# Hybrid mixer layer: transposes as DMA transposes on the SP queue, weights by casting DMAs from GpSimd, first two tiles interleaved, two PSUM banks for the GLA output

## The edit

Every TensorE transpose becomes a DMA transpose from SBUF to SBUF that SP issues among its loads and stores; the PSUM bank for transposes and the ScalarE copies out of it go. That bank becomes a second one for GLA's output. Weights are loaded by GpSimd with DMAs that cast float32 to bf16 straight into place, from a host layout with 8 KB in a row; the norm's gains move from the weights into the normalisation (a second operand on VectorE). Only four pieces of `w_out` still pass through staging. The programs of tiles 0 and 1 are written out jointly, and the order in the loop from tile 2 on is changed on each engine (SP's is shown below).

```diff
-BIG, SMALL, OB, TB = (0, 1, 2, 3), (4, 5), (6,), (7,)
+BIG, SMALL, OB = (0, 1, 2, 3), (4, 5), (6, 7)
...
-    nc = bass.Bass("TRN2", target_bir_lowering=False)
+    nc = bass.Bass("TRN2", target_bir_lowering=False, dynamic_dma_scratch_size=8192)
...
             def rows_in(t, j):
-                e.wait_ge(*released(("tr", t, j)))
+                e.wait_ge(t_x[j], 16 * (t + 1))
...
-                e.wait_ge(*released(("pt", t, NSUB - 1)))
+                for j in range(NSUB):
+                    e.wait_ge(t_p[j], 16 * (t + 1))
...
-            def tr(t, j):
-                b = begin(("tr", t, j), TB)
-                e.wait_ge(d_hb, NSUB * t + j + 1)
-                for c in range(8):
-                    m = e.transpose(out=PTB[:, c * 128:(c + 1) * 128], in_=HB[:, c * 128:(c + 1) * 128], identity=IDB[:, :])
-                m.then_inc(full[b], 1)
...
-            def ht(t, j):
-                b, n = slot["tr", t, j]
-                e.wait_ge(full[b], n)
-                kv_weights_read(e, t - 1)
-                e.activation(out=HT[t % 2][:, :, j * 128:(j + 1) * 128], in_=PTB[:, :].rearrange("p (c t) -> p c t", c=8), func=AF.Copy).then_inc(free[b], 1)
...
-                e.tensor_scalar(out=HB[:, :], in0=XL[i % 3][:, :], scalar1=SS[:, 4 * k + 2:4 * k + 3], scalar2=None, op0=ALU.mult).then_inc(d_hb, 1)
+                e.scalar_tensor_tensor(out=HB[j][:, :], in0=XL[i % 3][:, :], scalar=SS[:, 4 * k + 2:4 * k + 3], in1=XGB[:, :], op0=ALU.mult, op1=ALU.mult).then_inc(d_hb, 1)
...
+            def load_kv(i):
+                e.dma_start(out=W2[:, 8 + 4 * i:12 + 4 * i, :], in_=wkv_d[512 * i:512 * (i + 1), :].rearrange("(c p) n -> p c n", p=128)).then_inc(ld_kv, 16)
+
+            def load_w1(g, h):
+                e.dma_start(out=W1[:, g, 4 * h:4 * h + 4, :], in_=win_d[:, g * 4096 + h * 2048:g * 4096 + (h + 1) * 2048].rearrange("p (c n) -> p c n", c=4)).then_inc(ld_w1[g], 16)
+
+            def load_wo(i):
+                if i == 3:
+                    kv_weights_read(e)
+                e.dma_start(out=W2[:, 4 * i:4 * i + 4, :], in_=wout_d[i * 512:(i + 1) * 512, :].rearrange("(c p) n -> p c n", p=128)).then_inc(ld_wo, 16)
...
+            def tr(t, j):
+                e.wait_ge(d_hb, NSUB * t + j + 1)
+                if t > 1 and j == 0:
+                    for b, n in rows_read(t - 2):
+                        e.wait_ge(full[b], n)
+                e.dma_start(out=HT[t % 2][:, :, j * 128:(j + 1) * 128], in_=HB[j][:, :], transpose=True).then_inc(t_x[j], 16)
...
+            def ptr(t, j):
+                e.wait_ge(d_nrm, NSUB * t + j + 1)
+                if t:
+                    for hp in range(2):
+                        e.wait_ge(*filled(("pv", t - 1, hp)))
                 else:
+                    kv_weights_read(e)
+                e.dma_start(out=PT[:, :, j * 128:(j + 1) * 128], in_=PR[:, :, :].rearrange("p h m -> p (h m)"), transpose=True).then_inc(t_p[j], 16)
+
+            def ktr(t):
+                e.wait_ge(*released(("k", t)))
+                if t:
+                    for j in range(NSUB):
+                        e.wait_ge(*filled(("kv", t - 1, j)))
+                e.dma_start(out=KTK[:, :, :], in_=KD[:, :, :].rearrange("p k t -> p (k t)"), transpose=True).then_inc(t_k, 16)
+
+            def ytr(t, j):
+                e.wait_ge(*released(("o", t, j)))
+                sg_slots_free(e, t)
+                e.dma_start(out=SG[:, 8:12, j * 128:(j + 1) * 128], in_=YG[:, :], transpose=True).then_inc(t_y[j], 16)
...
+            for t in range(2, NT):
                 load_x(("O", t - 1, 0))
+                ptr(t, 0)
                 load_x(("O", t - 1, 1))
                 if t + 1 < NT:
                     load_x(("A", t + 1, 0))
                 store(t - 1, 0)
                 if t + 1 < NT:
                     load_x(("A", t + 1, 1))
+                ktr(t)
+                if t + 1 < NT:
+                    tr(t + 1, 0)
+                ptr(t, 1)
+                ytr(t, 0)
+                if t + 1 < NT:
+                    tr(t + 1, 1)
                 store(t - 1, 1)
+                ytr(t, 1)
```

More of the change, by code:

```diff
@@ L54, in sem @@
             return es.enter_context(nc.semaphore(name))
-        W1 = sb("W1", [128, 8, INW - 16], BF16)
-        with contextlib.ExitStack() as ses:
-            STG = [ses.enter_context(nc.sbuf_tensor("stg%d" % i, [128, 2048], F32)) for i in range(4)]
+        W1 = sb("W1", [128, 9, 8, 512], BF16)
         W2 = sb("W2", [128, 16, D], BF16)
@@ L194, in converted, with w1 @@
-        def converted(k):
-            return {"d": d_cw, "a": a_cw, "p": p_cw}[CONV[k]], CONV[0:k + 1].count(CONV[k])
+        GROUP = {"u0": 0, "u1": 1, "qk": 2, "v": 3, "xq": 4, "g0": 5, "g1": 6, "gt": 7, "gx": 8}
         def weights_in(e, t, grp):
             if t == 0:
-                for k, piece in enumerate(PIECES):
-                    if piece[0] == grp:
-                        e.wait_ge(*converted(k))
+                e.wait_ge(ld_w1[GROUP[grp]], 32)
+        def w1(dc, col, width):
+            return W1[:, col // 512, dc, col % 512:col % 512 + width]
@@ L212, in w2_loaded @@
         def w2_loaded(k):
-            return ld_w2[W2_PLACE[k]], 16 * (W2_PLACE[0:k + 1].count(W2_PLACE[k]))
+            return ld_w2[k % 2], 16 * (k // 2 - 3)
         def w2_converted(k):
[L216 to L233, removed]
+            return (a_w2 if k % 2 else d_w2), k // 2 - 3
+        def rows_read(t):
+            keys = [("u", t, p) for p in range(4)] + [("g", t, p) for p in (0, 1, 2, 3, 6, 7)] + [("xq", t, 0), ("xq", t, 1), ("q", t), ("k", t), ("glr", t)]
+            keys += [(w, t, j) for w in ("v", "gt") for j in range(NSUB)]
+            last = {}
+            for key in keys:
+                b, n = slot[key]
+                last[b] = max(n, last.get(b, 0))
+            return last.items()
@@ L407, in gla_kv @@
                     kc, hh = h // 2, h % 2
[L408 to L416, removed]
-            def tr(t, j):
-                b = begin(("tr", t, j), TB)
-                e.wait_ge(d_hb, NSUB * t + j + 1)
-                for c in range(8):
-                    m = e.transpose(out=PTB[:, c * 128:(c + 1) * 128], in_=HB[:, c * 128:(c + 1) * 128], identity=IDB[:, :])
+                    m = e.matmul(out=PB[b][hh * 64:(hh + 1) * 64, kc * 128:(kc + 1) * 128], lhsT=KTK[:, 2 * kc + j, hh * 64:(hh + 1) * 64], rhs=VT[j][:, h * 128:(h + 1) * 128], start=True, stop=True)
                 m.then_inc(full[b], 1)
@@ L427, in out @@
                 if t == 0 and j == 0 and nh == 0:
-                    for k in range(16):
-                        if W2_CONV[k] not in W2_CONV[k + 1:]:
-                            e.wait_ge(*w2_converted(k))
+                    e.wait_ge(ld_wo, 48)
+                    e.wait_ge(*w2_converted(10))
+                    e.wait_ge(*w2_converted(11))
                 first = j == 0 and nh == 0
@@ L436, in out @@
                     if first and fc == 8:
-                        e.wait_ge(*released(("yt", t, NSUB - 1)))
+                        for jj in range(NSUB):
+                            e.wait_ge(t_y[jj], 16 * (t + 1))
                     if first and fc in (0, 2, 4, 6):
@@ L457, in out_l @@
                     m.then_inc(full[b], 1)
[L459 to L464, removed]
             def mem_k(hp):
                 b = begin(("mk", hp), BIG)
-                weights_in(e, 0, "kv")
+                e.wait_ge(ld_kv, 32)
                 for mc in range(2):
-                    e.wait_ge(*released(("mt", mc)))
+                    e.wait_ge(t_mt[mc], 16)
                 for hh in range(2):
                     for dc in range(8):
-                        w, r = wkv(dc)
-                        m = e.matmul(out=PB[b][:, hh * MEM:(hh + 1) * MEM], lhsT=w[:, r + hp, hh * 128:(hh + 1) * 128], rhs=PT[:, dc, :], start=(dc == 0), stop=(dc == 7))
+                        w = 256 * hp + 128 * hh
+                        m = e.matmul(out=PB[b][:, hh * MEM:(hh + 1) * MEM], lhsT=wkv(dc)[:, w:w + 128], rhs=PT[:, dc, :], start=(dc == 0), stop=(dc == 7))
                 m.then_inc(full[b], 1)
@@ L515, in pe_program @@
+            lg(0, 5)
+            gla_kv(0, 0)
+            xq(1, 0)
+            tok(("v", 0, 1), 0, 1, O_V)
+            lg(0, 6)
+            lg(0, 7)
             scores(0, 1, 0)
-            ktr(0)
+            logits(1)
+            gla_kv(0, 1)
+            xq(1, 1)
             scores(0, 1, 1)
-            gla_o(0, 0)
-            gla_kv(0, 0)
+            gate(0, 6)
+            gate(0, 7)
             tok(("gt", 0, 0), 0, 0, O_GATE + 1024)
-            tok(("gt", 0, 1), 0, 1, O_GATE + 1024)
@@ L535, in pe_program @@
+            pair(("q", 1), 1, O_Q)
+            gla_o(0, 1)
+            lg(1, 2)
+            tok(("v", 1, 1), 1, 1, O_V)
+            pair(("k", 1), 1, O_K)
             gate(0, 2)
-            ytr(0, 1)
             gate(0, 3)
-            tr(1, 1)
-            pvals(0, 1)
-            gla_kv(0, 1)
-            for t in range(1, NT):
```

(377 more changed lines are left out.)

545 lines of the change are left out of this document (200 added, 345 removed).

## The program it belongs to

```python
h = rms_norm(x, norm_g)                              # x: [8, 4096, 1024] float32
proj = h @ w_in                                      # 1024 x 4624
u_lru, q_gla, k_gla, v_gla, g_lr, q_xa, gate = split(proj, [1024, 256, 256, 512, 16, 512, 2048])
u = causal_depthwise_conv(u_lru, conv_w, conv_b)     # width 4
y_lru = rg_lru(u, w_a, b_a, w_i, b_i, lam)           # a linear recurrence along the sequence
y_gla = gla(q_gla, k_gla, v_gla, g_lr, ...)          # 4 heads, chunked, RMSNorm by head
mem_n = rms_norm(mem, mem_norm_g)                    # 256 memory tokens
y_xa = memory_cross_attention(q_xa, mem_n, w_mem_kv) # 4 heads, softmax
y = concatenate([y_lru, y_gla, y_xa]) * silu(gate)   # width 2048
return rms_norm(x + y @ w_out, final_norm_g)
```

## Baseline

| what | value |
|---|---|
| time, median of 3 (range) | 1011.09 us (1010.68 to 1012.34) |
| profiled execution, its own time | 1015.56 us |
| its span (slowest of 8 cores; all 1003.0 to 1013.9) | 1013.9 us |
| TensorE busy | 915.8 us (90%) |
| VectorE / ScalarE / GpSimd busy | 776.4 / 752.0 / 602.7 us |
| chain that ended last: TensorE's share | 60% |

### One profiled run, no edit

The page is one execution under the profiler, slowest core; times in us unless marked ns, Lnnn a source line. Parts: engine busy times, 40 slices in busy tenths (PEclk is TensorE's granted clock), DMA queues, the critical chain, the costliest instruction groups (busy, mean ns, idle before and its releaser), DMA issues.

```text
span 1013.9 us, 24593 instructions; the slowest of 8 cores (1003.0 to 1013.9 us)
## 1 busy us (share of the span) xinstructions
PE 915.8 (90%) x7104; PEld 625.4 (62%) x7104; DVE 776.4 (77%) x1356; ACT 752.0 (74%) x1465; POOL 602.7 (59%) x874
## 2 busy tenths in 40 slices
PE   0396889999999999999999999999999999999985
PEld 0264656757575775757576675757576675757562
DVE  2547487787969788796969788796968779796975
ACT  3458786969687786959778686959778696968764
POOL 1462265574838567583848667483847657483853
PEclk9797979999999999999999999999999999999998
DMA  8989651202020121202011121203011120202002
GB/s 249 304 249 295 213 198 49 84 36 92 1 99 29 42 85 43 85 22 105 2 68 59 43 84 43 85 1 125 2 56 72 43 85 24 104 1 88 19 24 103
DMA packets 29041, 86.44 MB, mean 85 GB/s; under 512 B 3440, under 2 KB 3696, under 8 KB 28912
## 3 DMA queue, kind: packets, MB, share of 16 engines
q1 hardware_dynamic: 28912, 84.86, 24.5%
HBM read 68.08 MB, written 16.78 MB: 84 GB/s over the span
## 4 chain that ended last, share of the span: by engine, by line
PE 60%; DVE 10%; issue 8%; ACT 7%; DMA 7%; POOL 6%; SPq 1%; DVEq 0%; ACTq 0%; POOLq 0%
PE pb L263 26%; PE pb L440 17%; PE pb L282 7%; DMA stg<-w_in 5%; DVE Lm L1034 4%; DVE Lm L1028 3%; DMA xl<-w_out 2%; PE pb L324 2%; POOL SG L1433 2%; POOL OS L1407 1%; ACT ht L638 1%; PE pb L333 1%; ACT SG L645 1%; PE pb L334 1%; DVE OS L1122 1%
## 5 line engine op out<-in xcount | busy, mean ns | idle before, releaser
L263 PE MATMUL pb<-ht,W 128*128 128x256 bf16 x3584 | 419.3, 275 | 3.8 <-DVE W L1203 2.5
L263 PEld LDWEIGHTS pb<-ht,W 128*128 128x128 bf16 x3584 | 349.3, 99 | 57.6 <-issue 12.1
L440 PE MATMUL pb<-W,SG 128*128 128x512 bf16 x960 | 221.0, 381 | 8.2 <-POOL SG L1433 6.1
L1373 POOL TENSOR_SCALAR Lu<-lur,PV 128x256 f32<-128x256 f32 x128 | 98.0, 770 | 178.6 <-ACT lur L661 175.9
L440 PEld LDWEIGHTS pb<-W,SG 128*128 128x128 bf16 x960 | 90.4, 98 | 116.8 <-issue 20.2
L1433 POOL TENSOR_TENSOR SG<-Lm,SG 128x512 bf16<-128x512 f32 x64 | 94.7, 1488 | 51.9 <-DVE Lm L1034 34.4
L282 PE MATMUL pb<-W,ht 128*128 128x512 bf16 x512 | 123.1, 384 | 1.1 <-DVE Z L1057 1.1
L1379 POOL TENSOR_TENSOR Lu<-Lu,lt 128x256 f32<-128x256 f32 x128 | 117.2, 934 | 0.0
L1034 DVE TENSOR_TENSOR_SCAN Lm<-La,HST,Lm 128x256 f32<-128x256 f32 x120 | 106.9, 929 | 0.0
L1376 POOL TENSOR_SCALAR lt<-lur,PV 128x256 f32<-128x256 f32 x128 | 106.3, 839 | 0.0
L669 ACT ACTIVATE La<-pb,DP 128x256 f32<-128x256 f32 x128 | 61.1, 477 | 43.1 <-PE pb L334 42.7
(11 more groups left out here) (158 smaller groups left out, 1562.7 us busy)
## 6 DMA issues: line engine op xcount, KB each, us to landing
xl<-x SPq DMA_DIRECT2D x64, 512.0 KB, 4.1
stg<-w_in SPq DMA_DIRECT2D x18, 1024.0 KB, 12.9
out<-xl SPq DMA_DIRECT2D x32, 512.0 KB, 2.7
stg<-w_mem_kv SPq DMA_DIRECT2D x4, 1024.0 KB, 7.5
stg<-w_out SPq DMA_DIRECT2D x6, 512.0 KB, 5.2
FGB<-w_out SPq DMA_DIRECT2D x5, 512.0 KB, 5.8
xl<-w_out SPq DMA_DIRECT2D x5, 512.0 KB, 5.3
xl<-mem SPq DMA_DIRECT2D x2, 512.0 KB, 11.3
```

What stands on the lines that cost most here:

```text
L263: m = e.matmul(out=PB[b][0:width, off:off + T], lhsT=W1[:, dc, w1c(col):w1c(col) + width], rhs=HT[t % 2][:, dc, :], start=(dc == 0), stop= ...
L440: m = e.matmul(out=PB[b][:, :], lhsT=SG[:, fc, j * 128:(j + 1) * 128], rhs=W2[:, fc, nh * 512:(nh + 1) * 512], start=(n == 0), stop=(n == 15))
L1373: e.tensor_scalar(out=Lu[:, c % 4, :], in0=lr[:, i, 3:3 + T], scalar1=pv(PV_CONVW + c * 4 + 3), scalar2=pv(PV_CONVB + c), op0=ALU.mult, op ...
```

## Timing with the edit

Faster: a run takes 1.2% less time than it did.

The changed kernel takes 997.85 us (997.75 to 1002.23); beside it the kernel before took 1011.41 us. The ratio is 0.9876 with a 95% interval of 0.9848 to 0.9904: 1.2% faster, a fifth of the gain that was forecast (944 us).

What follows compares the result with a forecast made beforehand. TensorE was taken to bound the kernel, busy 696.5 of 720 us between 260 and 980 us. From 1011 us, 47 us off the steady part and 20 us off the start gave 944 us, range 915 to 985.

Steps and rivals of the forecast that it cites:

- Steady part: Tiles between 260 and 980 us: all transposes leave TensorE, 3.7 us a tile, 55 us over fifteen tiles, 47 us counted on.
- growing waits: Steady part: the other waits, 23.5 of 720 us, grow a little, so 47 us is counted on, not 55.
- Start: First 150 us: casts and hand-overs go, second tile's projections fill waiting time; 20 of 58 idle us come back.
- The 20 us that the start was to give back: First 150 us: transfers wait for staging buffers emptied by casts (16.7 + 15.3 + 10.0 us); 20 of 58 idle us return.
- The way to the other side: SP's in-order queue, each tile: 9 us transposes in series make 63 us a tile, kernel 1066 us; slower: chance 0.12.
- The end: Last 34 us of the kernel: stay as they are.

## Looking back

### Why the prediction was too low

The forecast was 944 us: 47 us off the steady part, 20 us off the start, nothing at the end. The measured time is 997.85 us against 1011.41 before. The parts are read on core 4, the slowest of the profile after, cut where TensorE begins the output projections of tile 1 and of tile 14.

1. **Steady part, right.** The 44 TensorE transposes of a tile cost 59 us over the kernel (3.7 us a tile), on an engine that was busy 97% of the time. After the change a tile takes 54.3 instead of 57.7 us: 3.4 us a tile, 44.5 us over 13 tiles. TensorE is busy for 97% of the stretch in both kernels (727 of 748 us before, 686 of 706 us after), so the shorter tile is less work and not fewer waits, and the 8 us that the forecast took off for growing waits did not show. The DMA transposes land in 2.4 to 4.0 us there and hide in the order of work. The second bank for GLA's output, changed at the same time, gives none of this: with one bank alone put back the kernel took 998.70 us. The loop's new order was not put back alone. VectorE's normalisation grew from 879 to 1332 ns and is in none of TensorE's longest waits.

2. **Start, wrong in sign; this step failed.** The prediction counted what the start would lose (casts and their hand-overs), gave 20 us back for it, and put the DMA transposes that the start gains, beside the streaming weights, at nothing. The start came out 26 us longer, an error of 46 us, most of the miss. The main cause: the transposes of the first tiles moved from TensorE, which had time there (busy for 21 of the first 60 us before), to the DMA engines, which were full there (busy share 0.91 before, 1.03 after). GpSimd's casting loads are no longer held back by staging buffers, so 13 MB of weights are issued by 24 us; the transposes and SP's loads share the 16 DMA engines with them. Tile 0's two row transposes land 25.9 us after issue (median) beside the weights, later ones 3.3 us while no weights move, and TensorE's first matmul comes at 59.8 us. Later transposes of the start (keys 13.7 us, softmax weights 14.1 us) wait the same way, one after another on the chain of waits that ends last.

   Three runs carry this. With all transposes of the start back on TensorE, the output projection of tile 1 begins at 196.9 instead of 224.5 us on the six cores that kept the changed kernel's mean clock, and their median span is 967.5 instead of 992.1 us; the other two cores, at a lower clock, took 984 us, so this is a gain of cores and not of the kernel's time (986.15 us). The kernel before had 200.1 us at that point, with about 2.2 us more work ahead of it, so the transposes account for the whole loss against it within 1 us. With tile 0's rows alone back on TensorE the kernel took 986.64 us. With a quarter of the weights' bytes and every transpose left on DMA the kernel took 953.23 us (three quarters of those weights left out): the transposes of its start land in 2.7 to 4.3 us in the median, the first pair, beside what is left of the weights, in 10.9 us. Part of that gain is the loads and the weights themselves coming earlier.

   The Trainium skill says in DMA: Bandwidth & Descriptors, section Issuing engines are not separate DMA queues, that DMAs from any engine end up on the same 16 DMA engines and interleave; the trace agrees, with 25.9 against 3.3 us for the same transposes. The Trainium skill's section Queues, rings and completion order, on the same page, says that a DMA engine alternates between queues by whole packets. That this sets back a transfer of many small packets most is an inference that no run here tests. Nor does a run separate it from the issue itself, which for tile 0's second row transpose held SP's queue for 15.3 us.

3. **The 20 us that the start was to give back.** They are not there while the weights' bytes come as they do. With the transposes back on TensorE, tile 1's output projection begins 3 us before that of the kernel before, not 20, and 2 of the 3 are work that has moved behind this point: the gains (21 to 23 us to land in the start) and tile 1's rows (18.8 us on the chain) still queue behind weights. The prediction took the rows of the casts for loads waiting on staging buffers; those rows show the casting engines idle for 30 us (6.0 + 13.6 + 10.8) until a load had landed. SP's queue did wait for casts as well, the most for VectorE's (us in total, times, longest, in the first 150 us before, core 4), but the DMA engines were busy through most of it (0.81):

```profile
SPq L1525 <- DVE W L1203: 22.5, 7, 7.6
```

Holding the weights back until tile 0's rows were transposed brought the first matmul to 28 us and left the time at 998.71 us: the weights then met the memory rows' transposes (27.2 us) and tile 1's rows (31.9 us). So the waits move along while the bytes are the same; how much an order with every load throttled would gain was not tried.

4. **The way to the other side was named, and dismissed by the wrong rows.** It asked whether a transpose could take 9 us in every tile, and answered with the 4.1 us of a plain load, a median over the whole run. For the loop that was right (2.4 to 4.0 us); for the start it wasn't. In the page before, loads of the start already stood out, pieces of `w_in` (twice the bytes) and the memory rows:

```profile
stg<-w_in SPq DMA_DIRECT2D x18, 1024.0 KB, 12.9
...
xl<-mem SPq DMA_DIRECT2D x2, 512.0 KB, 11.3
```

5. **The end.** Forecast unchanged, 3 us longer from tile 14's output projection on (59.7 to 62.7 us); about 2 of them are the gate projection and scores that now come behind this point.

### What to carry to other kernels

Price an operation that moves to DMA by the stage it runs in: there, by the latency of transfers beside that stage's other traffic, not by a median over the run. Moving work off the bounding engine paid only where it was the bound; in a stage where the engine waits for DMA, its idle time makes the old place free. A staging buffer that looks like a brake may also be the throttle that keeps short, urgent transfers from queueing behind long ones; no run here put the throttle back to test that.

### What the runs showed of the hardware

- A DMA transpose of [128, 1024] bf16 from SBUF to SBUF lands in 3.3 to 3.4 us in a stretch without weight loads, and one of [128, 512] in 2.4 to 4.0 us. Where they met casting loads the medians by kind were 9 to 27 us, the longest single one 30.1 us. SP's queue is held too: the issue of tile 0's second row transpose took 15.3 us, and with tile 0's rows on TensorE that of one transpose of memory rows 10.15 us, where an issue takes about 1.2 us in the loop; the loads behind it wait.
- With the start's transposes on TensorE, some cores had a lower granted clock. In the profiled run core 7 had 0.82 of 2.4 GHz (mean of the stretch, between the two levels) from 100 to 260 us, with TensorE busy 155 of 160 us; core 0 had 0.97 with 150 of 160 us.

```profile
100.00:260.00 160.00, 155.07 (x1003) 101.62 (x1002) 108.93 (x193) 106.95 (x208) 87.17 (x129) 0.82 0.44 93
```

From 120 to 200 us cores 6 and 7 had 0.81, and cores 4 and 5, of the same die, 1.00, with TensorE about as busy (77 and 78 against 76 of 80 us). All four runs of this kernel have cores with a mean clock of 0.954 or less, and no core of the other kernels' runs is under 0.957. That suggests the denser start as the reason and doesn't show it; why those cores is open.
